# Eight branch-gate tiles of a hybrid decoder trunk: seven products each in two banks, weight sums on GpSimd

## The diff under test

All eight gate tiles of a layer now take seven products. A tile has a bank X, whose first half holds one open sum that ScalarE copies out after the first, second and third stage, and a bank Z. Before product n = 2, 4 and 6 goes into the open sum, ScalarE must have copied what stood there. The first product of tile 3 and later waits for the last read of the bank by the tile before it ("gate last"). GpSimd makes the four weight sums of each tile (128x512 each), VectorE makes two additions per tile instead of six operations, and the fillers are whole products. Names in the list of places are kept; "uz", for one, lies on TensorE between the products uz and qt of a group. The token sums move to their own 2048 columns of the arena.

```diff
-GATE_PLACES = (("num", 4), ("heads", 4), ("masks 0 a", 8), ("masks 0 b", 4), ("inverse 0 p", 2), ("inverse 0 a", 2), ("inverse 0 b", 2),
-               ("inverse 0 c", 2), ("uz 0", 2), ("y 0 a", 5), ("y 0 b", 4), ("y 0 c", 2), ("next", 3),
-               ("masks 1 a", 8), ("masks 1 b", 4), ("inverse 1 p", 2), ("inverse 1 a", 5), ("inverse 1 b", 2),
-               ("inverse 1 c", 4), ("uz 1", 2), ("y 1 a", 5), ("y 1 b", 4), ("y 1 c", 2), ("tail", 14))
-GATE_BANK = (2, 3, 6, 7, 6, 7, 6, 7)
+GATE_PLACES = (("num", 2), ("heads", 2), ("masks 0 a", 3), ("masks 0 b", 2), ("inverse 0 p", 1), ("inverse 0 a", 1),
+               ("inverse 0 b", 1), ("inverse 0 c", 1), ("uz 0", 1), ("y 0 a", 2), ("y 0 b", 2), ("y 0 c", 1), ("next", 1),
+               ("masks 1 a", 3), ("masks 1 b", 2), ("inverse 1 p", 1), ("inverse 1 a", 2), ("inverse 1 b", 1),
+               ("inverse 1 c", 2), ("uz 1", 1), ("y 1 a", 2), ("y 1 b", 2), ("y 1 c", 1), ("tail", 5))
+GATE_BANKS = ((0, 1), (2, 3)) + ((6, 7),) * 6
...
+            def gate_sums(l, ct):            # GpSimd
...
+                if ct == 0:
+                    po.wait_ge(*DV.at(l, "prep 1"))
+                elif ct == 1:
+                    po.wait_ge(*PE.at(l, "mk 1"))
+                else:
+                    po.wait_ge(*PE.at(l, f"gate {ct - 2} 5"))
...
+                po.tensor_tensor(s1, a21, a22, ALU.add).then_inc(gate_summed, 1)
+                po.tensor_tensor(s3, a11, a21, ALU.subtract).then_inc(gate_summed, 1)
+                po.wait_ge(gate_summed, done + 1)
+                po.tensor_tensor(s2, s1, a11, ALU.subtract).then_inc(gate_summed, 1)
+                po.wait_ge(gate_summed, done + 3)
+                po.tensor_tensor(s4, a12, s2, ALU.subtract).then_inc(gate_summed, 1)
...
+                def gate_sigmoids(ct):       # ScalarE
+                    act(branch_gates[:, ct, 0], branch_gates[:, ct, 0], ACT.Sigmoid)
+                    act(branch_gates[:, ct, 1, P:T], branch_gates[:, ct, 1, P:T], ACT.Sigmoid, f"gates {ct}")
+
+                def gate_copies(ct, n):
...
+                    if n in (0, 2, 3, 4, 6):
+                        ac.wait_ge(*PE.at(l, f"gate {ct} {n}"))
+                    if n == 0:
+                        act(out_[:, 0, 0:P], ps[:, bank_x, 0:P], ACT.Copy, f"gate first {ct}")
+                    if n == 1 and ct:
+                        gate_sigmoids(ct - 1)
+                    if n == 2:
+                        act(out_[:, 0, P:T], ps[:, bank_x, 0:P], ACT.Copy, f"gate second {ct}")
+                    if n == 3:
+                        act(out_[:, 1, P:T], ps[:, bank_z, P:T], ACT.Copy, f"gate shared {ct}")
+                    if n == 4:
+                        act(out_[:, 1, 0:P], ps[:, bank_x, 0:P], ACT.Copy, f"gate third {ct}")
+                    if n == 6:
+                        ac.wait_ge(*DV.at(l, f"gate adds {ct}"))
+                        act(out_[:, 1, 0:P], ps[:, bank_x, 0:P], ACT.Sigmoid, f"gate last {ct}")
...
                     gates(f"uz {g}")         # ScalarE, not changed: fillers of "uz" first,
                     for n in range(2):       # then the two copies that qt waits for
                         ac.wait_ge(*PE.at(l, f"uz {g} {n}"))
                         act(uz[:, 4 * n:4 * n + 4, :], quad(3 * n), ACT.Copy, f"uz {g} {n}")
...
+                def gate_adds(ct):           # VectorE
...
+                    free(V.tensor_tensor(part[:, 0], part[:, 0], ps[:, bank_z, 0:T], ALU.add))
+                    free(V.tensor_tensor(part[:, 1, P:T], part[:, 1, P:T], part[:, 1, 0:P], ALU.add), f"gate adds {ct}")
...
-                pair_sums("gates 0")
-                pair_sums("gates 1")
...
+                    if n == 0:               # TensorE: each seventh() is four 128x128x128 matmuls
+                        pe.wait_ge(*landed(l, U_GATES + ct))
+                        if ct >= 2:
+                            pe.wait_ge(*(AC.at(l, f"gate last {ct - 1}") if ct >= 3 else DV.at(l, "num read")))
+                        seventh(x_, rows(a11), x11, True, False)
+                    if n == 1:
+                        if ct >= 3:
+                            pe.wait_ge(*DV.at(l, f"gate adds {ct - 1}"))
+                        seventh(w_, rows(a12), x21, True, True)
+                    if n == 2:
+                        pe.wait_ge(gate_summed, summed + 3)
+                        pe.wait_ge(*AC.at(l, f"gate first {ct}"))
+                        seventh(x_, s2, t2, False, False)
+                    if n == 3:
+                        seventh(z_, s1, t1, True, False)
+                    if n == 4:
+                        pe.wait_ge(*AC.at(l, f"gate second {ct}"))
+                        seventh(x_, s3, t3, False, False)
+                    if n == 5:
+                        pe.wait_ge(gate_summed, summed + 4)
+                        pe.wait_ge(*AC.at(l, f"gate shared {ct}"))
+                        seventh(z_, s4, x22, False, True)
+                    if n == 6:
+                        pe.wait_ge(*AC.at(l, f"gate third {ct}"))
+                        seventh(x_, rows(a22), t4, False, True)
```

More of the change, by code:

```diff
@@ L118 @@
 PAIRS = (("k 1", 2, 0, (2, 0), (2, 128)), ("q 1", 0, 1, (5, 128), (5, 256)), ("mk 0", 2, 0, (6, 0), (6, 128)),
-         ("mk 1", 0, 1, (6, 256), (7, 0)),
-         ("gates 0", 0, 0, 0, None),
-         ("gates 1", 2, 1, 1, None))
+         ("mk 1", 0, 1, (6, 256), (7, 0)))
 PAIR_NAMES = [pair[0] for pair in PAIRS]
@@ L133, in pair_uses @@
     _, _, _, top, bottom = PAIRS[PAIR_NAMES.index(label)]
-    return [U_GATES + top] if bottom is None else [NC + b for b in sorted({top[0], bottom[0]})]
-GATE_PLACES = (("num", 4), ("heads", 4), ("masks 0 a", 8), ("masks 0 b", 4), ("inverse 0 p", 2), ("inverse 0 a", 2), ("inverse 0 b", 2),
[3 rows of a table removed]
-GATE_BANK = (2, 3, 6, 7, 6, 7, 6, 7)
+    return [NC + b for b in sorted({top[0], bottom[0]})]
+GATE_PLACES = (("num", 2), ("heads", 2), ("masks 0 a", 3), ("masks 0 b", 2), ("inverse 0 p", 1), ("inverse 0 a", 1),
[3 rows of a table added]
+GATE_BANKS = ((0, 1), (2, 3)) + ((6, 7),) * 6
 def gate_steps(place):
-    first = 32
+    first = 2 * 7
     for name, n in GATE_PLACES:
         if name == place:
-            return range(first, first + n)
+            return [divmod(s, 7) for s in range(first, first + n)]
         first += n
@@ L314, in trunk @@
         tiny = sb("tiny", [4, 4])
-        arena = sb("arena", [P, 16128])
+        arena = sb("arena", [P, 16128 + 2048])
         taken = [0]
@@ L386, in trunk @@
         in_sums = view(ada_stage[:, :, :, :].rearrange("p a b c -> p (a b c)"), 2, 4, 4, P)
-        in_t_sums = view(arena[:, 3072:5120], 4, 4, P)
+        in_t_sums = view(arena[:, 16128:16128 + 2048], 4, 4, P)
+        flat_sums = [in_sums[:, 1], view(arena[:, 14080:16128], 4, 4, P)]
         in_parts = view(xn[:, 1, 0:5 * P], 5, P)
-        gate_parts = view(xn[:, 0, 0:4 * P], 4, P)
         shift_tmp = view(xn[:, 0, 0:512], 2, T)
@@ L417, in trunk @@
         stored = sem("stored")
+        gate_summed = sem("gate_summed")
         gu_ready = sem("gu_ready")
@@ L457, in pair_weights, with gate_weights, gate_sum @@
             _, _, _, top, bottom = PAIRS[PAIR_NAMES.index(label)]
-            if bottom is None:
-                w = view(slot(l, U_GATES + top, 2048), 2, 8, P)
-                return w[:, 0], w[:, 1]
             return tile_weights(l, top), tile_weights(l, bottom)
         def parts_of(label):
[L465 to L468, removed]
             return in_parts, in_parts[:, 3 + PAIR_NAMES.index(label) % 2, :]
+        def gate_weights(l, ct):
+            w = view(slot(l, U_GATES + ct, 2048), 2, 8, P)
+            return w[:, 0, 0:4], w[:, 0, 4:8], w[:, 1, 0:4], w[:, 1, 4:8]
+        def gate_sum(ct, n):
+            if ct % 2:
+                return flat_sums[ct // 4][:, n].rearrange("p (a b) c -> p a b c", b=2)
+            return raw[:, 2 * n:2 * n + 2, 1:T + 1].rearrange("p a (b c) -> p a b c", b=2)
         def up_use(half, p):
@@ L650, in _ @@
                   .then_inc(*PO.step("constants" if n == 1 else None))
+            def gate_sums(l, ct):
+                a11, a12, a21, a22 = (a.rearrange("p (a b) c -> p a b c", b=2) for a in gate_weights(l, ct))
+                s1, s2, s3, s4 = (gate_sum(ct, n) for n in range(4))
+                done = 4 * (KT * l + ct)
+                if ct == 0:
[4 more added lines that the diff above has]
+                    po.wait_ge(*PE.at(l, f"gate {ct - 2} 5"))
+                if ct == 5:
+                    po.wait_ge(*DV.at(l, "y_m"))
+                po.wait_ge(*landed(l, U_GATES + ct))
+                po.tensor_tensor(s1, a21, a22, ALU.add).then_inc(gate_summed, 1)
[4 more added lines that the diff above has]
+                po.tensor_tensor(s4, a12, s2, ALU.subtract).then_inc(gate_summed, 1)
             for l in range(DEPTH):
                 for half in range(2):
+                    for ct in range(half * KT):
+                        gate_sums(l, ct)
```

(85 more changed lines are left out.)

## What the kernel has to compute

```python
D_MODEL, SEQ, DEPTH, D_FF = 1024, 256, 2, 2816

for l in range(DEPTH):
    h = modulate(rms_norm(x, norm_g[l, 0]), sh0, sc0)
    x = x + (0.5 * (1 + gt0)) * swiglu(h, ffn_w_in[l, 0], ffn_w_out[l, 0])
    h = modulate(rms_norm(x, norm_g[l, 1]), sh1, sc1)
    x = x + (1 + gt1) * token_mixer(h, mix_w_in[l], ...)
    h = modulate(rms_norm(x, norm_g[l, 2]), sh2, sc2)
    x = x + (0.5 * (1 + gt2)) * swiglu(h, ffn_w_in[l, 1], ffn_w_out[l, 1])

def token_mixer(h, w_in, ...):
    p_r, p_m, p_g = jnp.split(h @ w_in, [RWKV_COLS, RWKV_COLS + MLSTM_COLS], axis=-1)
    y_r = rwkv7_branch(p_r, ...) @ branch_w_rwkv
    y_m = mlstm_branch(p_m, ...) @ branch_w_mlstm
    g_r, g_m = jnp.split(sigmoid(p_g), 2, axis=-1)        # 2 x 1024 gate columns
    return (g_r * y_r + g_m * y_m) @ w_out
```

## Where the time went without the edit

| | |
|---|---|
| median of three runs | 1456.64 us (1455.08 to 1456.85) |
| profiled execution | 1456.28 us, span 1454.5 us |
| granted TensorE clock, mean | 0.996 |
| TensorE matmul busy | 1429.5 us (98%) x12856 |
| VectorE busy | 1046.0 us (72%) |
| ScalarE busy | 298.9 us (21%) |
| GpSimd busy | 72.7 us (5%) |
| chain that ended last | TensorE 93%, VectorE 3%, DMA 2%, ScalarE 1% |

### One profiled run, no edit

One profiled execution on the slowest core, in us unless ns is written; L12 is line 12 of the kernel. 1 busy time (PEld: TensorE's weight loads), 2 busy tenths in 40 slices (PEclk: granted clock), 3 DMA queues, 4 the chain that ended last, 5 costly groups with the idle time before them and its releaser, 6 DMA issues.

```text
span 1454.5 us, 29261 instructions
## 1 busy us (share of the span) xinstructions
PE 1429.5 (98%) x12856; PEld 1336.0 (92%) x12856; DVE 1046.0 (72%) x1777; ACT 298.9 (21%) x586; POOL 72.7 (5%) x141
## 2 busy tenths in 40 slices
PE   6999999999999999999999999999999999999998
PEld 3999999788988889999989999988898889999998
DVE  5699888788534659997988886787963446756656
ACT  2211101542223031110031110035222311211101
POOL 7000000000000000000000000000000000000000
PEclk9999999999999999999999999999999999999999
DMA  9999776443422557987767886453342247466440
GB/s 343 305 317 326 280 294 186 123 130 102 117 60 76 187 203 244 313 308 262 254 217 244 279 276 234 148 164 130 116 116 60 60 145 244 162 203 203 173 146 30
DMA packets 214015, 283.04 MB, mean 195 GB/s; under 512 B 13256, under 2 KB 177472, under 8 KB 213888
## 3 DMA queue, kind: packets, MB, share of 16 engines
q1 hardware_dynamic: 194944, 211.11, 44.5%
q0 software_dynamic: 17952, 69.21, 13.1%
q10 hardware_dynamic: 992, 0.85, 0.2%
HBM read 280.10 MB, written 1.05 MB: 193 GB/s over the span
## 4 chain that ended last, share of the span: by engine, by line
PE 93%; DVE 3%; DMA 2%; ACT 1%; SPq 1%; issue 1%; ACTq 0%; DVEq 0%
PE ps L1742 93%; DMA arena<-in_ada_w_dram 1%; PE ps L1746 1%; DMA ada_stage<-in_ada_w_dram 1%; DVE ada_acc L999 1%; SPq L541 1%; DVE arena L1601 0%; ACT rs L669 0%; ACT hT L669 0%; DVE ada_turn L1005 0%; DVE ada_red L1006 0%; DVE arena L1221 0%; DVE arena L1224 0%; DVE arena L1222 0%; DVE hT L1037 0%
## 5 line engine op out<-in xcount | busy, mean ns | idle before, releaser
L1742 PE MATMUL ps<-hT,ring 128*128 128x128 f32 (+2 forms) x2528 | 420.8, 322 | 3.5 <-ACT hT L669 3.5
L1742 PEld LDWEIGHTS ps<-hT,ring 128*128 128x128 f32 (+1 forms) x2528 | 363.0, 191 | 45.2 <-ACT hT L669 9.3
L1742 PE MATMUL ps<-y_both,arena 128*128 128x128 f32 x2304 | 266.7, 275 | 0.7 <-issue 0.7
L1742 PEld LDWEIGHTS ps<-y_both,arena 128*128 128x128 f32 x2304 | 261.8, 192 | 1.2 <-issue 1.2
L1742 PEld LDWEIGHTS ps<-arena 64*64 64x64 f32 (+1 forms) x3792 | 221.7, 154 | 18.3 <-issue 11.1
L1742 PE MATMUL ps<-arena 64*64 64x64 f32 (+3 forms) x3792 | 235.4, 243 | 2.7 <-DVE arena L1224 1.4
L1742 PE MATMUL ps<-arena,ring 128*128 128x128 f32 (+1 forms) x1232 | 169.0, 289 | 0.0
L1742 PEld LDWEIGHTS ps<-arena,ring 128*128 128x128 f32 x1232 | 156.2, 192 | 4.3
L999 DVE SCALAR_TENSOR_TENSOR ada_acc<-ada_stage,cond,ada_acc 128x1024 f32<-128x1024 f32 (+1 forms) x119 | 148.9, 1251 | 6.3 <-DMA ada_stage<-in_ada_w_dram 2.7
L1742 PE MATMUL ps<-y_both,ring 128*128 128x128 f32 (+1 forms) x1024 | 150.8, 301 | 0.0
L1742 PEld LDWEIGHTS ps<-y_both,ring 128*128 128x128 f32 x1024 | 138.7, 192 | 6.3
(11 more groups left out here) (303 smaller groups left out, 1377.2 us busy)
## 6 DMA issues: line engine op xcount, KB each, us to landing
ring<-in_ffn_w_in_dram SPq DMA_DIRECT2D x88, 1024.0 KB, 7.7
ada_stage<-in_ada_w_dram POOLq DMA_DIRECT2D x66, 1024.0 KB, 5.5
ring<-in_ffn_w_out_dram SPq DMA_DIRECT2D x44, 1024.0 KB, 6.6
ring<-in_mix_w_in_dram SPq DMA_DIRECT2D x46, 512.0 KB, 5.0
ring<-in_mix_w_in_dram SPq DMA_DIRECT2D x12, 1024.0 KB, 5.5
ring<-in_mix_w_in_dram SPq DMA_DIRECT2D x6, 1536.0 KB, 6.3
ring<-in_mix_w_out_dram SPq DMA_DIRECT2D x8, 1024.0 KB, 5.2
arena<-in_ada_w_dram SPq DMA_DIRECT2D x6, 1024.0 KB, 17.3
```

The costliest lines, as they stand in the source:

```text
L1742: return nc.tensor.matmul(out_, lhsT, rhs, start=start, stop=stop, **kw)
```

## Measured

Change in run time: +1.5%.

The changed kernel takes 1476.76 us (median of four, 1475.93 to 1480.59) against 1456.28 us before, also a median of four (the 1456.64 us above was that of three): 20.5 us slower, a ratio of 1.0148 with a 95% interval of 1.0131 to 1.0165. The forecast was 1460.5 us, in a range of 1454 to 1465 us.

A forecast was written before the change was run, and what follows sets the result against it. The prediction took TensorE to bound the mixer (busy 98% of the span, 93% of the chain of waits). With 8.5 us off and 13.3 on, it summed to 1461.4 us, said 1460.5 because some waits overlap, range 1454 to 1465 us.

The forecast's parts named there:

- GpSimd's sums have ten products' time and should not be waited for: GpSimd's weight sums for the gate tiles: they have ten products' time, so no wait was expected and no cost added.
- A plain tile takes 6.96 us, one of seven products 6.25, so twelve tiles save 8.5 us: TensorE's gate tiles, six in each layer: seven products instead of a plain tile save 0.71 us each, 8.5 us.
- Two additions of VectorE ahead of the inverse's steps, with shorter cover at 'next', may cost 1.5 us over both layers: Group 1 and the place "next": VectorE's two additions before the inverse's steps and shorter cover may cost 1.5 us, both layers.
- At uz the copies come 1.8 us later, 7.2 us in all: Place "uz": a gate read ahead of ScalarE's two copies starts qt 1.8 us later; two groups, two layers, 7.2 us.
- At tile 1 ScalarE's change of function tables costs 0.6 us, twice: Tile 1: ScalarE's table change (1.28 us) precedes the copy that product 2 waits for; about 0.6 us, twice.
- A tile that starts directly behind the last read costs 0.85 us, four times: Tiles 5 and 7 directly behind tiles 4 and 6: a read and two handovers, about 0.85 us, four times, 3.4 us.
- the forecast's other terms: Mixer: 8.5 us saved on products, against 13.3 us added by waits at "uz", last reads, tile 1 and "next".
- The opposite case that was named: Waits at "uz" mostly absorbed, 8.5 us come through less about 4: 1452 us; faster by over 0.2% had chance 0.2.

## Review

### Why the prediction was wrong

The main cause of the slowdown is that GpSimd's 128x512 weight sums (64 additions of about 1.3 us) ran beside VectorE's additions with two SBUF operands and held them up, so that TensorE waited for VectorE. With these sums cut to 128x16 the kernel took 1463.69 us instead of 1476.76: 13.1 of the 20.5 us. With all work kept and only tile 7's sums begun after group 0's head sums it took 1468.62, 8.1 us less. The kernel before, with such additions on GpSimd and nothing else, went from 1456.06 to 1462.19 us.

Step by step:

- "GpSimd's sums have ten products' time and should not be waited for", put at nothing, is the step that failed. It asked only whether the sums come in time. They did: no TensorE matmul in the mixer waits for GpSimd. (The profile puts one gap of the weight loads, 2.80 us ahead of product 2 of tile 1, down to GpSimd; but tile 1's sums had ended at 360.5 us, and the product's start at 378.24 came with ScalarE's copy.) What the sums did to VectorE on the way was not asked: 0.69 us became 1.71 and 1.63, and 0.28 became 1.05. It could have been asked from the profile before, where GpSimd was idle in the mixer, so that every duration of VectorE there was that of VectorE alone.
- "A plain tile takes 6.96 us, one of seven products 6.25, so twelve tiles save 8.5 us" held in size: with GpSimd's sums small and ScalarE's two orders mended, the fillers of layer 0 streamed for 3.9 us less, about 7.8 us for both layers.
- "Two additions of VectorE ahead of the inverse's steps, with shorter cover at 'next', may cost 1.5 us over both layers" held where GpSimd's sums were small: that stretch then took 0.75 us more than before, in each layer, with a wait of 0.54 us. With GpSimd's whole sums on the same stretch four VectorE operations took 3.03 us longer, the wait was 3.49 us in each layer, and TensorE's clock halved behind it.
- "At uz the copies come 1.8 us later, 7.2 us in all" had the right mechanism and was too large. From the filler's start to qt it is 2.50 us instead of 1.06, so 1.44 us four times, 5.8 us. The gate read and the two copies came as forecast, but qt started 0.05 us after the second copy; the 0.34 us that the forecast added as a handover was, in the kernel before, TensorE still at its filler (413.56 + 1.06 = 414.62).
- "At tile 1 ScalarE's change of function tables costs 0.6 us, twice" was undersized: TensorE idled 2.63 us there. ScalarE could not begin the change (1.28 us) before VectorE had finished tile 0's additions at 376.27, and then still had the last read of tile 0 ahead of the copy; by its own row the forecast had tile 1 begin at 374.87, so that product 2 could begin near 376.7. With ScalarE's reads of tile 1 in front of the last read of tile 0 the kernel took 1472.90 us, 3.9 less. With GpSimd's sums small the wait was still 1.98 us; about 0.65 us of the 2.63 are thus VectorE's addition (0.94 instead of 0.28 us) and the rest is order.
- "A tile that starts directly behind the last read costs 0.85 us, four times" came out at 0.7 us each. A wait of 0.88 us at product 4 of tile 7, where ScalarE's copy stood behind a square root that waits for VectorE, once in each layer, was overlooked.

With the failed step taken out, the forecast's other terms gave 4.8 us over before, and the run with GpSimd's sums cut small measured 7.6. They are that close partly by luck: the time at "uz" was 1.4 us too much and that of the four starts behind a last read 0.6, while tile 1 (1.98 us where 0.6 was said, twice) and tile 7 (1.1 us twice where nothing was said) were 5 us too little.

The opposite case that was named, with the waits at "uz" absorbed and 1452 us, did not come. Even with GpSimd's sums made small and both orders on ScalarE mended, the kernel took 1455.14 us, equal to before within its interval (0.9985 to 1.0004): in layer 0 3.9 us less streaming, and 2.5 us at ScalarE's reads, 0.75 at the wait on VectorE and 0.3 at tile 1 given back.

Do the parts add up? In medians the small sums, the "uz" copies first and tile 1's reads first gave 13.1, 3.5 and 3.9 us, and all three 21.6, each good to about 3 us. In the traces, counted from behind the start of the program, they gave 14.4, 4.7 and 5.4, together 24.5, and all three at once 23.7. Small sums and tile 1's reads first both removed the same 2.6 us (0.65 us of waiting at tile 1 in each layer and one half-speed stretch of 1.3), and in the runs with "uz" first and tile 1 first the half-speed stretches behind the waits of 3.49 us were 0.85 and 1.0 us longer. 24.5 less 2.6 plus 1.9 is 23.8.

Open: no run removed the last waits at ScalarE's reads, so that the remaining gain would then appear is argued, not shown.

### What to carry to other kernels

Before work goes to an idle engine, list what the busy engines do in the same microseconds: here a GpSimd addition of 1.27 us made a VectorE addition with two SBUF operands up to 1.02 us longer, so start them where VectorE reads PSUM or reduces. An accumulator that another engine must read between products turns a stream into a chain of handovers; place those reads in program order ahead of nothing urgent, and behind nothing that waits. When a saving of 0.7 us per tile is priced, price each new wait by everything that the engine behind it must first wait for; at tile 1 the table load alone was priced, 0.6 us, and the wait was 2.63.

### What the runs showed of the hardware

TensorE's granted clock fell to half after some waits of 2.5 us and more. Windows of the changed kernel in layer 0: the wait of 3.49 us, then the stretches behind it (bounds; length; busy time and records of TensorE, weight loads, VectorE, ScalarE, GpSimd; then the clock, DMA share, GB/s).

```profile
447.90:451.37 3.47, 0.00 (x0) 0.03 (x1) 3.40 (x6) 0.60 (x1) 1.59 (x2) 1.00 0.00 0
451.37:452.90 1.53, 1.53 (x33) 1.41 (x33) 0.91 (x3) 0.00 (x0) 0.00 (x0) 0.66 0.00 0
452.90:454.90 2.00, 2.00 (x10) 1.77 (x9) 0.97 (x3) 0.00 (x0) 0.00 (x0) 0.50 0.19 7
454.90:456.20 1.30, 1.30 (x33) 1.16 (x32) 0.00 (x0) 0.66 (x2) 0.00 (x0) 0.86 0.58 202
```

The product of eight records at 452.90, otherwise 1.0 to 1.1 us to the next start, took 2.0. At 0.50 the engine is at 1.2 of its 2.4 GHz. The same fall followed the wait of 3.49 us in layer 1, and both such waits in the runs with only the uz copies or only tile 1's reads put first. Behind the wait of 2.63 us at tile 1 it came in one layer and not in the other: 24 records took 4.24 us in layer 1 and 2.92 in layer 0, in the run with the uz copies first it was layer 0 (4.18) and not layer 1 (2.92), and in the run with tile 7's sums late it was neither (2.92 in both, behind the same 2.63 us). Behind waits of 1.98 us it did not come (2.92 in both layers). "TensorE: Matmul & The Clock Gate" of the Trainium skill, in "Part 1: The HAM clock gate", says that the clock goes to half when the engine idles. The trace agrees behind all six waits of 3.49 us, and behind two of the six between 2.49 and 2.65 us. It costs 1.2 to 1.5 us a time in the changed kernel (up to 2.2 in the other two runs), which is why a wait of 3.49 us cost over 4.

Which VectorE operations grew beside GpSimd's sums is not only a matter of two operands: a `TENSOR_SCALAR` on 128x8 elements, with one tensor input in SBUF, took 0.47 us instead of 0.17 in the changed kernel and 0.72 in the kernel before with GpSimd's additions. Reductions (0.73 us), additions with one operand in PSUM (0.42) and, in that last run, a transpose (0.45) kept their lengths.
